# A two-layer trunk with retention, latent attention and routed experts: residual stream and norms with tokens on the partitions, output projections with tokens as the stationary side

## The chip, the cores and the metric

The kernel runs on one core of a Trainium2 chip. The metric is the device time of one execution, in microseconds (us). The engines work from their own instruction streams and meet at semaphores: TensorE multiplies (in the profile PE, and PEld for loading the stationary operand), ScalarE is ACT, VectorE is DVE, GpSimd is POOL, and SyncE (SP) issues most loads. On-chip memory is SBUF (128 partitions) and PSUM, where TensorE writes; GpSimd has no operand in PSUM here.

## What is computed

512 prompt tokens and 8 sample tokens (one each of 8 sequences, with cached past) go through two layers of width D = 1024. The sample tokens use their own modulation.

```python
for l in range(DEPTH):                                  # 2
    sh1, sc1, g1, sh2, sc2, g2 = jnp.split(c_silu @ w_ada[l] + b_ada[l], 6, axis=-1)
    if l == N_A_LAYERS:                                 # ahead of layer 1
        ckv, kpe = mla_kv_stream(x, c_silu, ...)        # modulated norm of x, down projection
    h = modulate(rmsnorm(x, norm_mix_g[l]), sh1, sc1)   # h * (1 + scale) + shift
    if l < N_A_LAYERS:
        y, s_new = retention_mixer(h, ...)              # 4 heads of 256, ends in @ ret_w_out
    else:
        y = mla_out(attend(q_lat, q_pe, ckv, kpe), w_uv, w_o)   # 8 heads of 128
    x = x + g1[:, None, :] * y
    h = modulate(rmsnorm(x, norm_ffn_g[l]), sh2, sc2)
    x = x + g2[:, None, :] * moe_ffn(h, ...)            # 16 experts, top 2, plus one shared expert
return rmsnorm(x, final_norm_g), states, ckv, kpe
```

All of it is in float32. The outputs are the two results y_p and y_s, the retention states, and the latent rows with their rotary keys.

## The kernel before

The order on every engine is written out by hand, one Python block per engine, and is the order of the program. PSUM groups are handed from TensorE to the engine that empties them (`claim` and `taken` on TensorE, `grp` and the counter `freed` on the reader). Weights of 1 to 2 MB go through `wring`, six slots that SyncE refills in program order as each is released (`load`, `used`, `free_slot`); inside the expert loops eight places are used, the two extra in other tiles. `arena` is a scratch tile cut up differently in every stage.

The residual stream is `xT`, with features on the partitions: [128, 8, 2, 260], eight feature tiles, two halves of 256 prompt tokens and 4 sample tokens. Every projection is `project` (matmuls at L454): a 128x128 block of the weight is stationary, 260 columns of tokens move. So the output projections (four retention heads "y", then "mo" for layer 1, and the shared expert's down projection "sd") give eight groups each, feature tile by feature tile, and `residual` on VectorE (L1515 to L1518) adds each to `xT` with the gate as a scalar per partition.

A norm (`norm_sum` on TensorE, `norm` on ScalarE and VectorE) squares `xT` on ScalarE (L1171), sums over the partitions by matmuls with a matrix of ones (L454, 128x260; for the two norms ahead of the experts GpSimd adds six of the tiles first, L1991), takes the root on ScalarE (L1175) and the reciprocal on VectorE (L1483), scales each feature tile on VectorE (L1486) and shifts it on ScalarE (L1185). The experts' input is needed with tokens on the partitions, so TensorE turns it (L722), ScalarE copies it and its queue stores it to DRAM (`h_rows`), from where GpSimd gathers rows for the experts.

The expert loop handles units of 64 routed rows. Five of the eight shared-down groups stand inside it, between experts:

```python
SHARED_AFTER = (3, 6, 9, 11, 13)
```

and three behind it. Then the experts' rows are gathered from DRAM by GpSimd (L2053), two per token; ScalarE weighs the first (L1290), VectorE adds the second (L1773), TensorE turns the sum (L866), and VectorE adds it to `xT` with the gate (L1792). Behind the last layer comes the final norm, then transposes on TensorE (L1106), copies and stores by ScalarE (L1404).

At the start the tokens are loaded as rows, turned on TensorE (L560) and copied to `xT`; the first norm follows, then the first modulation vectors ("ada": strips of 32 rows, four beside each other on TensorE), then the first query projection.

## Time and profile before

| what | value |
|---|---|
| median of three runs | 1696.29 us (1695.8 to 1696.33) |
| profiled execution, its own time | 1697.38 us |
| its span | 1695.8 us |
| TensorE busy | 1574.8 us, 93% |
| VectorE, ScalarE, GpSimd busy | 470.9, 310.1, 209.2 us |
| read from and written to DRAM | 349.36 and 32.77 MB, 225 GB/s over the span |
| granted TensorE clock, mean | 0.958 |

Times in the trace are counted from the start of the span. A group of the trace is named by the line of the kernel; where a helper records everything (L454 is `mm`), the names of the tiles tell groups apart. An idle time stands with the instruction that follows it, and with what released it.

### The profile page before, as it was taken

The numbers are of one execution on the slowest core, as the hardware profiler recorded it, in microseconds if no ns is written. First come the engines' busy times: TensorE is split into PE (matmuls) and PEld (weight loads), VectorE is DVE, ScalarE is ACT, GpSimd is POOL, SyncE is SP. The second block draws the span as 40 slices with busy tenths as digits, with TensorE's granted clock in tenths as the row PEclk, the third lists the DMA queues.
The fourth block names the chain that finished last, engine by engine and source line by source line (L and its number), as shares of the span: only waits on it lengthen the run. The fifth ranks groups of instructions, "written<-read, shape, count | busy, mean of one in ns | idle before, by whom it ended". The sixth has DMA issues, their size and how long they took to land.

```text
span 1695.8 us, 30546 instructions
## 1 busy us (share of the span) xinstructions
PE 1574.8 (93%) x12491; PEld 1176.6 (69%) x12491; DVE 470.9 (28%) x1218; ACT 310.1 (18%) x606; POOL 209.2 (12%) x305
## 2 busy tenths in 40 slices
PE   6999999999989999999975989998989999999975
PEld 4777868768657877777654866555868777777754
DVE  2413234042264101011115545554133011101125
ACT  2111020110133011111103413222041111111113
POOL 0200000000010311111112131000102111111130
PEclk9999999999999999999996989999989999999986
DMA  9938266483495399799975131001741789999941
GB/s 356 379 127 279 100 211 220 148 292 135 162 371 195 105 370 359 271 363 384 390 246 207 47 111 46 8 25 54 294 150 51 259 306 343 361 328 384 385 163 68
DMA packets 209687, 383.94 MB, mean 226 GB/s; under 512 B 31023, under 2 KB 78053, under 8 KB 209454
## 3 DMA queue, kind: packets, MB, share of 16 engines
q1 hardware_dynamic: 161492, 325.36, 53.2%
q0 software_dynamic: 35392, 40.28, 7.3%
q10 hardware_dynamic: 12698, 16.75, 2.9%
q8 instruction: 84, 1.38, 0.3%
q14 instruction: 21, 0.17, 0.0%
HBM read 349.36 MB, written 32.77 MB: 225 GB/s over the span
## 4 chain that ended last, share of the span: by engine, by line
PE 83%; DVE 7%; DMA 7%; ACT 2%; issue 1%; POOL 0%; DVEq 0%; SPq 0%; POOLq 0%; ACTq 0%
PE PS L454 77%; DMA wring<-moe_w_up 3%; PE PS L788 2%; PE PS L802 1%; DMA y_rows<-arena 1%; DVE xT L1792 1%; DVE hT L1486 1%; DVE rs L1483 1%; DMA arena<-y_rows,didx 1%; PE PS L498 1%; DVE wring L1865 1%; DMA arena<-x_sample 1%; PE PS L1067 1%; DVE arena L1773 1%; DMA wring<-mla_w_o 0%
## 5 line engine op out<-in xcount | busy, mean ns | idle before, releaser
L454 PE MATMUL PS<-wring,arena 128*64 128x128 f32 (+4 forms) x5648 | 421.8, 312 | 11.7 <-DMA wring<-moe_w_up 8.2
L454 PE MATMUL PS<-hT,wring 128*128 128x260 f32 (+2 forms) x1696 | 371.0, 385 | 13.0 <-ACT hT L1185 10.0
L454 PEld LDWEIGHTS PS<-wring,arena 128*64 128x64 f32 (+2 forms) x5648 | 304.2, 135 | 112.1 <-issue 87.9
L454 PEld LDWEIGHTS PS<-hT,wring 128*128 128x128 f32 (+1 forms) x1696 | 314.5, 190 | 66.6 <-issue 17.0
L1135 ACT ACTIVATE arena<-PS 128x512 f32<-128x512 f32 (+4 forms) x132 | 86.6, 659 | 574.2 <-PE PS L454 416.4
L454 PE MATMUL PS<-arena 128*64 128x128 f32 (+7 forms) x1296 | 160.9, 342 | 2.8 <-DVE arena L1579 1.3
L454 PEld LDWEIGHTS PS<-arena 128*64 128x64 f32 (+2 forms) x1296 | 113.3, 161 | 50.0 <-issue 35.6
L1749 DVE TENSOR_TENSOR arena<-arena,PS 128x128 f32<-128x128 f32 x92 | 26.5, 289 | 361.0 <-PE PS L454 361.0
L454 PE MATMUL PS<-arena,wring 128*128 128x260 f32 (+1 forms) x448 | 96.8, 397 | 0.7 <-DVE arena L1833 0.7
L454 PEld LDWEIGHTS PS<-arena,wring 128*128 128x128 f32 (+1 forms) x448 | 78.4, 187 | 17.7 <-issue 5.2
L1265 ACT ACTIVATE arena<-PS 128x128 f32<-128x128 f32 x92 | 25.5, 278 | 252.5 <-PE PS L454 252.5
L454 PE MATMUL PS<-arena,hT 128*128 128x260 f32 x256 | 59.3, 387 | 2.8 <-ACT arena L1135 2.8
L454 PEld LDWEIGHTS PS<-arena,hT 128*128 128x128 f32 x256 | 47.6, 190 | 19.4 <-issue 8.1
L2043 POOL DMA_DIRECT2D y_rows<-arena x46 | 40.1, 871 | 138.7 <-ACT arena L1135 114.8
L1970 POOL DMA_DIRECT2D wring<-cache_kpe x64 | 34.5, 539 | 176.1 <-issue 104.5
L454 PE MATMUL PS<-wring,hT 128*128 128x256 f32 x256 | 55.9, 379 | 0.0
L1515 DVE TENSOR_TENSOR tmp<-PS,mod 128x8 f32<-128x8 f32 x56 | 9.3, 166 | 167.1 <-PE PS L454 167.0
L2028 POOL DMA_INDIRECT arena<-h_rows,idxc x50 | 49.7, 994 | 41.5 <-POOL idxc L2024 40.2
L1751 DVE COPY arena<-PS 128x128 f32<-128x128 f32 x92 | 26.9, 292 | 96.2 <-PE PS L802 96.2
L454 PE MATMUL PS<-wring,csT 128*32 128x512 f32 x448 | 53.6, 597 | 0.0
L454 PEld LDWEIGHTS PS<-wring,hT 128*128 128x128 f32 x256 | 48.6, 190 | 6.6
L2024 POOL COPY idxc<-idx 128x1 int32 (+1 forms) x50 | 9.1, 183 | 348.3 <-PE PS L788 337.8
(278 smaller groups left out, 1393.4 us busy)
## 6 DMA issues: line engine op xcount, KB each, us to landing
wring<-w_ada SPq DMA_DIRECT2D x24, 2048.0 KB, 13.5
wring<-moe_w_gate SPq DMA_DIRECT2D x24, 2048.0 KB, 16.1
wring<-moe_w_up SPq DMA_DIRECT2D x24, 2048.0 KB, 19.8
wring<-moe_w_down SPq DMA_DIRECT2D x24, 2048.0 KB, 17.2
wring<-ret_w_in SPq DMA_DIRECT2D x16, 1024.0 KB, 8.1
y_rows<-arena POOLq DMA_DIRECT2D x62, 256.0 KB, 12.2
wring<-state_ret SPq DMA_DIRECT2D x8, 1024.0 KB, 11.9
out_state_s<-wring ACTq DMA_DIRECT2D x8, 1024.0 KB, 11.0
```

Of the source, the lines that this page charges most:

```text
L454: return pe.matmul(out, lhsT=lhsT, rhs=rhs, start=start, stop=stop)
L498: last = pe.transpose(g[:, c * P:(c + 1) * P], apart[:, u % 2, c * P:(c + 1) * P], ident)
L788: last = pe.transpose(psT[:, j * P:(j + 1) * P], rows[:, j * P:(j + 1) * P], ident)
L802: pe.transpose(psX[:, c * P:(c + 1) * P], hid[:, c * P:(c + 1) * P], ident).then_inc(s["ht_done"], 1)
L1067: last = pe.transpose(g[:, at + j * P:at + (j + 1) * P], pr_[:, TRI[i] + j * P:TRI[i] + (j + 1) * P], ident)
L1135: cp = lambda o, i, **k: act.activation(o, i, ACT.Copy, **k)
L1265: act.activation(sg[:, c * P:(c + 1) * P], psG[:, c * P:(c + 1) * P], ACT.Silu).then_inc(s["sg_ready"], 1)
L1749: tt(hid[:, part], sg[:, part], psU[:, part], ALU.mult).then_inc(s["hid_ready"], 1)
L1751: dve.tensor_copy(hidT[:, c, :], psX[:, part]).then_inc(s["hidT_ready"], 1)
L1970: eng.dma_start(w[:, bass.ds(pg * (LAT + ROPE) + at, width)], A[cache][bass.ds(page, 1)].rearrange("a p c -> p (a c)")).then_inc(landed_se ...
L2028: pool.indirect_dma_start(out=rows, out_offset=None, in_=h_dram[l].rearrange("t (h c) -> (t h) c", h=2), in_offset=bass.IndirectOffsetOnAx ...
L2043: pool.dma_start(y_units[bass.ds(b, 1)].rearrange("a h t c -> (a h) t c"), yout[u]).then_inc(s["stored"][u], 16)
```

## The change

The residual stream becomes `xk` ("x_tokens"), [128, 4, 1024], with tokens on the partitions; the eight sample tokens stay feature-major in `xs`. With that:

- Output projections (`out_rows`): for each of four tiles of 128 tokens the token tile is stationary and the weight moves, 512 columns at a time (two halves into one group). The samples are done apart, as strips of 32 rows (`samples_out`), turned back (`turn_samples`) and added (`add_samples`). Layer 1's projection needs both halves of its weight from its first strips on.
- Gates, scales and shifts now vary along the row. They are turned into rows on TensorE (`turn_mods`), stored to DRAM (`put_mods`, tensor `mod_rows`), and loaded into all 128 partitions by DMA (`mod_row`, 512 KB in SBUF each): layer 0's first gate with every head's weights, the rows A (scale) and B (shift) and layer 1's first gate by GpSimd's queue, the second gates by SyncE's after routing, and the final gain behind layer 1's loop.
- Residual: VectorE multiplies a tile out of PSUM by the gate row and adds it (`residual`, `x_add`).
- Norm: ScalarE squares a tile with its sum in the same instruction and takes the root, one number per token. Ahead of the experts VectorE multiplies by the inverse root and row A, GpSimd adds row B, the rows go to DRAM as they are, and TensorE turns them for the projections. At the start and ahead of layer 1 the tiles are scaled by the inverse root as rows, turned, and modulated per feature, shared by ScalarE and VectorE.
- Combine: the gathered rows stay rows; VectorE gates tiles 0 and 2 and GpSimd tiles 1 and 3, and VectorE adds them. The result leaves as rows by SyncE's queue, with no transposes.
- Three shared-down groups stand inside the loop, five and the samples' strips behind it. The first shared gate group is done by halves of the tokens, and a matrix of 1/256 becomes ones with the factor in a VectorE instruction.

On TensorE, from the last head's output projection to the router and the first shared group. `wring` holds the weights, `arena` the tokens (before: moving; after: stationary), `y_samples` the samples, `rw` the router. Before:

```order
L454 MATMUL PS<-arena,wring 128x260 x32
L498 MATMUL PS<-shape_tables_sb,apart 128x128 x4
L454 MATMUL PS<-hT,shape_tables_sb 128x260 x4
L722 MATMUL PS<-shape_tables_sb,hT 128x128 x32
L722 MATMUL PS<-shape_tables_sb,h_samples 8x128 x8
L454 MATMUL PS<-hT,rw 32x260 x16
L454 MATMUL PS<-hT,wring 128x260 x16
```

After:

```order
L480 MATMUL PS<-wring,y_samples 32x256 x8
L480 MATMUL PS<-wring,arena 128x512 x4
L587 MATMUL PS<-shape_tables_sb,arena 128x128 x2
L480 MATMUL PS<-wring,arena 128x512 x4
L480 MATMUL PS<-tmp,shape_tables_sb 128x64
L480 MATMUL PS<-wring,arena 128x512 x8
L532 MATMUL PS<-shape_tables_sb,apart 128x128 x4
L571 MATMUL PS<-shape_tables_sb,arena 128x128 x16
L480 MATMUL PS<-hT,wring 128x260 x8
L571 MATMUL PS<-shape_tables_sb,arena 128x128 x16
L480 MATMUL PS<-hT,rw 32x260 x16
```

The projection's 32 matmuls of 260 columns became strips and 16 of 512 columns in four token tiles, with the samples' two transposes and their sum of squares between tiles. The products with ones are gone, and half a shared gate group stands between the turning of the first two tiles and that of the last two, which also comes ahead of the router.

On VectorE, in the combine behind layer 0's expert loop. Before, from the fourth tile's combine to the samples', with the combine at L1773 and the addition at L1792:

```order
L1773 SCALAR_TENSOR_TENSOR arena<-wring,arena 128x1024
L1792 SCALAR_TENSOR_TENSOR xT<-PS,mod,xT 128x128 x8
L1773 SCALAR_TENSOR_TENSOR arena<-wring,arena 8x1024
L1792 SCALAR_TENSOR_TENSOR xT<-PS,mod,xT 128x128 x8
L1796 TENSOR_TENSOR arena<-PS,mod 128x64
L1798 TENSOR_TENSOR xT<-xT,arena 128x16x4
L1472 SCALAR_TENSOR_TENSOR acol<-mod,cols 128x72
```

After, from the first tile's combine to the second's addition, with the combine at L2029, a gate at L2034, the addition at L1695 and the reciprocal of a tile's root at L2070:

```order
L2029 SCALAR_TENSOR_TENSOR wring<-wring,arena 128x1024
L2034 TENSOR_TENSOR wring<-wring,arena 128x1024
L1695 TENSOR_TENSOR x_tokens<-x_tokens,wring 128x1024
L2029 SCALAR_TENSOR_TENSOR wring<-wring,arena 128x1024
L2029 SCALAR_TENSOR_TENSOR wring<-wring,arena 8x1024
L2046 TENSOR_TENSOR tmp<-PS,mod 128x64
L2049 TENSOR_TENSOR x_samples<-x_samples,tmp 128x64
L1658 TENSOR_TENSOR tmp<-x_samples 128x64
L2029 SCALAR_TENSOR_TENSOR wring<-wring,arena 128x1024
L2070 RECIPROCAL x_rms<-x_rms 128x1
L1695 TENSOR_TENSOR x_tokens<-x_tokens,wring 128x1024
```

Before, each tile's combine was followed, over a transpose on TensorE, by its eight additions; now a gate stands there, for the first tile on VectorE itself, for the second on GpSimd, with three combines ahead of its addition.

On GpSimd, from the norm ahead of layer 0's experts to the first gather of rows. Before, the sums of squares:

```order
L1991 TENSOR_TENSOR hT<-hT 128x520 x6
L2001 DMA slot_table<-arena 34x64
L2008 DMA slot_table<-shape_tables_sb,didx 2176x1 x10
L2013 DMA arena<-slot_table 34x64 x2
L2024 COPY idxc<-idx 128x1
L2028 DMA arena<-h_rows,idxc 128x512
```

After, the two broadcast loads of rows A and B, and the four shifts:

```order
L2298 DMA arena<-mod_rows 128x1024
L2299 DMA arena<-mod_rows 128x1024
L2306 ISA
L2306 TENSOR_TENSOR arena<-arena 128x1024 x4
L2311 DMA slot_table<-arena 34x64
L2318 DMA slot_table<-shape_tables_sb,didx 2176x1 x10
L2323 DMA arena<-slot_table 34x64 x2
L2334 COPY idxc<-idx 128x1
```

The six additions of squares became four shifts of a whole tile, behind two loads on the same queue; two gates follow the gathers at the end of the loop.

The core of the diff:

```diff
-SHARED_AFTER = (3, 6, 9, 11, 13)
...
+SHARED_AFTER = (3, 7, 11)
...
+        xk = sb("x_tokens", [P, 4, D])
+        xs = sb("x_samples", [P, DT, NS])
...
+        def mod_row(name):
+            return mr_dram[MROW[name]:MROW[name] + 8, :].rearrange("(a t) n -> a (t n)", a=1).broadcast_to([P, D])
...
+            def samples_out(name, lhs, rhs):
+                g = flat(claim(name, "act", 1))
+                for k in range(len(lhs)):
+                    for j in range(4):
+                        last = mm(g[32 * j:32 * j + 32, 0:RD], lhs[k], rhs(k, j), k == 0, k == len(lhs) - 1)
+                last.then_inc(group_done, 1)
...
+            def out_rows(names, lhs, rhs, samples_lhs, samples_rhs, extra):
+                samples_out(names("ys"), samples_lhs, samples_rhs)
+                for i in range(4):
+                    g = claim(names(i), "dve")
+                    for n in range(2):
+                        for k in range(len(samples_lhs)):
+                            last = mm(g[:, n, :], lhs(k, i), rhs(k, n), k == 0, k == len(samples_lhs) - 1)
                     last.then_inc(group_done, 1)
...
+                    if i == 0:
+                        turn_samples(names("yst"), names("ys"), ysb)
+                    if i == 1 and extra:
+                        sum_samples()
...
-                w = load(("wout", h), [(lambda w: w3(w, 2, D), ktile(A["ret_w_out"][0][h * RD:(h + 1) * RD]))])
+                w = load(("wout", h), [(lambda w: w3(w, 2, D), ktile(A["ret_w_out"][0][h * RD:(h + 1) * RD])),
+                                       (lambda w: w[:, 2 * D:3 * D], mod_row(("g1", 0)))])
                 w = w3(w, 2, D)
                 pe.wait_ge(y_ready, h + 1)
-                for t in range(DT):
-                    project(("y", h, t), "dve", [w[:, k, t * P:(t + 1) * P] for k in range(2)],
-                            [yT[:, k, :, :] for k in range(2)])
+                out_rows(lambda n: ("y", h, n), lambda k, i: yT[:, k, i // 2, (i % 2) * P:(i % 2) * P + P],
+                         lambda k, n: w[:, k, n * 512:(n + 1) * 512], [ysT[:, k, :] for k in range(2)],
+                         lambda k, j: w[:, k, j * RD:(j + 1) * RD], h == RH - 1)
...
+                    i, n = t // 2, t % 2
+                    for k in range(FT):
+                        last = mm(g, shT[:, k, i // 2, (i % 2) * P:(i % 2) * P + P], w[:, k, n * 512:(n + 1) * 512],
+                                  k == 0, k == FT - 1)
...
+            wo = [w3(load(("wo", c), [(lambda w: w3(w, DT, 512), ktile(A["mla_w_o"][0][:, c * 512:(c + 1) * 512]))]),
+                     DT, 512) for c in range(2)]
+            out_rows(lambda n: ("mo", n), lambda k, i: hT[:, k, i // 2, (i % 2) * P:(i % 2) * P + P],
+                     lambda k, n: wo[n][:, k, :], [csT[:, k, :] for k in range(MH)],
+                     lambda k, j: wo[j // 2][:, k, (j % 2) * RD:(j % 2) * RD + RD], True)
...
+            def root_of_tile(i, junk, need):
+                act.wait_ge(x_tile, need)
+                link(act.activation(junk, xk[:, i, :], ACT.Square, accum_out=ssq[:, i:i + 1]))
+                act.activation(rstd[:, i:i + 1], ssq[:, i:i + 1], ACT.Sqrt, scale=1 / D, bias=cst("eps")).then_inc(root_ready, 1)
...
+            def x_add(i, cols_, what):
+                xt[0] += 1
+                tt(xk[:, i, cols_], xk[:, i, cols_], what, ALU.add).then_inc(x_tile, 1)
...
+            def residual(name, i, row):
+                g = flat(grp(name))
+                settled_x()
+                tt(tmpx, g, row, ALU.mult).then_inc(freed, 1)
+                settled("x")
+                x_add(i, slice(0, D), tmpx)
...
+            def scale_row(l, i):
+                dve.wait_ge(root_ready, 1 + 8 * l + i + 1)
+                link(dve.reciprocal(rstd[:, i:i + 1], rstd[:, i:i + 1]))
+                stt(hk[:, i, :], xk[:, i, :], rstd[:, i:i + 1], rowA, ALU.mult, ALU.mult).then_inc(hk_scaled, 1)
...
+            def gate_here(l, i):
+                y2 = y_pair(l, i)[1]
+                link(tt(y2, y2, g2row, ALU.mult))
...
+            def combined(l, i):
+                if i % 2:
+                    dve.wait_ge(L[l]["gated"], 2 * l + i // 2 + 1)
+                x_add(i, slice(0, D), y_pair(l, i)[1])
...
+            def put_out(i):
+                dve.wait_ge(root_ready, 13 + i + 1)
+                if i == 0:
+                    dve.wait_ge(L[1]["g2_in"], 32)
+                link(dve.reciprocal(rstd[:, i:i + 1], rstd[:, i:i + 1]))
+                stt(y_pair(1, i)[0], xk[:, i, :], rstd[:, i:i + 1], gfin_row(), ALU.mult, ALU.mult).then_inc(out_ready, 1)
...
+            def shift_rows(l):
+                pool.wait_ge(ab_in, 32 * (l + 1))
+                for i in range(4):
+                    pool.wait_ge(hk_scaled, 4 * l + i + 1)
+                    pool.tensor_tensor(hk[:, i, :], hk[:, i, :], rowB, ALU.add).then_inc(hk_ready, 1)
```

## Rows read from the trace of the kernel before

**Rows 1.** The page: busy shares, chain by engine, one costly group, one DMA issue.

```profile
PE 1574.8 (93%) x12491; PEld 1176.6 (69%) x12491; DVE 470.9 (28%) x1218; ACT 310.1 (18%) x606; POOL 209.2 (12%) x305
PE 83%; DVE 7%; DMA 7%; ACT 2%; issue 1%; POOL 0%; DVEq 0%; SPq 0%; POOLq 0%; ACTq 0%
L454 PE MATMUL PS<-wring,csT 128*32 128x512 f32 x448 | 53.6, 597 | 0.0
y_rows<-arena POOLq DMA_DIRECT2D x62, 256.0 KB, 12.2
```

**Rows 2.** Busy time by stretch: us, then each engine's, TensorE clock, DMA share, GB/s.

```profile
1328.00:1630.00 302.00, 301.40 (x3674) 224.66 (x3670) 32.83 (x111) 41.42 (x96) 48.97 (x72) 1.00 0.94 340
1630.00:1696.00 66.00, 38.75 (x160) 29.72 (x160) 28.80 (x70) 17.88 (x22) 11.32 (x11) 0.72 0.29 102
```

**Rows 3.** TensorE in order of time, start: start us, us, work, idle before.

```profile
20.77 10.26 PE L454 MATMUL PS<-hT,shape_tables_sb 128*128 128x260 f32 x32 [1.16 <-ACT hT L1171]
45.82 30.73 PE L454 MATMUL PS<-hT,wring 128*128 128x260 f32 x128 [4.96 <-ACT hT L1185]
```

**Rows 4.** TensorE in order of time, last head to shared experts.

```profile
483.64 14.19 PE L454 MATMUL PS<-arena,wring 128*128 128x260 f32 x64
531.04 4.33 PE L454 MATMUL PS<-hT,wring 128*128 128x260 f32 x19
```

**Rows 5.** TensorE in order of time, start of the latent query projection.

```profile
951.10 7.28 PE L454 MATMUL PS<-arena,wring 128*128 128x260 f32 x32
```

**Rows 6.** TensorE in order of time, layer 1's output projection, norm, loop.

```profile
1187.98 57.74 PE L454 MATMUL PS<-hT,wring 128*128 128x260 f32 x256 [0.61 <-DMA wring<-mla_w_o]
1274.97 14.19 PE L454 MATMUL PS<-hT,wring 128*128 128x260 f32 x64
1602.47 3.77 PE L454 MATMUL PS<-arena,hT 128*128 128x260 f32 x16
```

**Rows 7.** TensorE, then ScalarE's DMA queue, in order of time, tail.

```profile
1631.33 10.76 PE L454 MATMUL PS<-arena,hT 128*128 128x260 f32 x48 [1.39 <-ACT arena L1135]
1649.04 1.97 PE L866 MATMUL PS<-shape_tables_sb,arena 128*128 128x128 f32 x8 [6.96 <-DVE arena L1773]
1693.63 0.53 ACTq L1404 DMA_DIRECT2D out_y_s<-arena  x1
```

**Rows 8.** TensorE in order of time, wide matmuls: strips, then down-projection.

```profile
113.47 1.92 PE L454 MATMUL PS<-wring,csT 128*32 128x512 f32 x16
871.39 3.65 PE L454 MATMUL PS<-wring,arena 128*64 128x512 f32 x16
```

**Rows 9.** VectorE by form: count, busy us, mean ns.

```profile
L1773 DVE SCALAR_TENSOR_TENSOR arena<-wring,arena 128x1024 f32<-128x1024 f32 x4 | 5.1, 1285 | 0.9 <-DVE xT L1792 0.9
L1559 DVE TENSOR_TENSOR arena<-arena 128x512 f32<-128x512 f32 x16 | 11.0, 688 | 0.3
```

**Rows 10.** ScalarE by form: count, busy us, mean ns.

```profile
L1135 ACT ACTIVATE arena<-PS 128x1024 f32<-128x1024 f32 x18 | 18.3, 1021 | 221.6 <-PE PS L454 204.6 <-PE PS L1106 9.3 <-DMA h_rows<-arena 6.4
```

**Rows 11.** All engines in order of time, 492.5 to 496 us.

```profile
493.38 1.28 POOL L1991 TENSOR_TENSOR hT<-hT 128x520 f32<-128x520 f32 x1 [0.84 <-ACT hT L1171]
493.48 1.22 DVE L1518 TENSOR_TENSOR xT<-xT,tmp 128x8 f32<-128x8 f32 x1
495.47 0.16 DVE L1518 TENSOR_TENSOR xT<-xT,tmp 128x8 f32<-128x8 f32 x1
```

**Rows 12.** SyncE's DMA queue in order of time, last head.

```profile
477.01 0.38 SPq L2166 DMA_DIRECT2D wring<-ret_w_out  x1
```

**Rows 13.** The tile ret_w_out's loads.

```profile
DMA to landing us min/median/max: 5.1/8.5/9.4
```

**Rows 14.** TensorE's waits in layer 0's loop: us, times, longest.

```profile
PE PS L454 <- DMA wring<-moe_w_up: 8.2, 3, 4.1
```

**Rows 15.** The tile mla_w_o's loads.

```profile
L2166 SPq DMA_DIRECT2D wring<-mla_w_o x2: 410/492/574, 1179.5 to 1180.0; - x2
DMA to landing us min/median/max: 8.2/11.3/14.4
```

811 lines of the change are left out of this document (505 added, 306 removed).

## The prediction

> **What bounds the kernel now.** I read the page's busy shares and the chain that ended last first. The reader is to see TensorE busy 93% of the span and holding 83% of the chain, with VectorE and DMA at 7% each [rows 1]: time can be won only where TensorE waits or does less. Then the busy time by stretch [rows 2]: the second expert loop leaves TensorE no gap (301.40 of 302 us), but behind it comes a tail of 66 us with TensorE busy for 38.75. Then TensorE in order of time at each seam that the change touches: the start [rows 3], the last head's output projection up to the first shared-expert work [rows 4], the latent query projection behind the first loop [rows 5], the second layer's output projection and norm [rows 6], the tail [rows 7]. Last the prices of single instructions [rows 8 to 11] and what the trace says of loads [rows 12 to 15].
>
> The span is 1695.8 us; that execution took 1697.4, 1.1 above the median of 1696.3. I sum against 1697.4 and take the 1.1 off at the end. 0.2%, 3.4 us, is about what a measurement can tell from no change.
>
> **The change part by part**
>
> *Price of a matmul.* An fp32 matmul shows as two records. With 260 columns, 64 records take 14.19 us, 0.222 each [rows 4]. With 512 columns and half the rows, two side by side, 16 take 3.65, so 0.228 for 512 columns; strips, four side by side, take 1.92 for 16 [rows 8]. I price a 512-column record of the full array at 0.432, in proportion to its columns and the 0.222, and 16 strip records of 256 columns at 0.86 to 0.96.
>
> *Heads 0 to 2.* Each output projection took 14.19. It becomes 32 records of 512 columns (13.8), 16 strip records (0.86) and two transposes (0.3): 14.95, +0.75. The transposes of modulation rows between heads add 0.6. 3 x 0.75 + 0.6 = **+2.9**. The gate row makes each 1 MB load 512 KB longer; the last head's was issued at 477.01 [rows 12] and needed at 483.64 [rows 4]: **+0.5**, between 0 (it lands with the weights) and 4 (half of the longest landing, 9.4 [rows 13], on the path).
>
> *Start.* The sum of squares on TensorE, 10.26, goes [rows 3]. In its place ScalarE squares and then scales four token tiles before TensorE turns them, eight instructions of 1.02 [rows 10] or a little more, which with a table load and the turns eats about 7 of the 10: modulation 3.1 earlier. TensorE's 4.96 of wait for modulation [rows 3] shrinks by 2, since ScalarE and VectorE now share it in one instruction per column block. And the first query projection took 30.73 for 128 records, where 0.222 each gives 28.4: its stall of 2.3 in the middle goes. **-7.4**, between -5 and -10 (the modulation's weights or its arithmetic decide).
>
> *Last head to the shared experts, layer 0.* Before, from the projection's start to the first "up" group: 531.04 - 483.64 = 47.4 [rows 4]. Now, counted from that start: tiles end at 4.3, 8.4, 12.0 and 15.5. For each, VectorE makes a product out of PSUM and an addition (1.33 each, twice the 0.69 of 512 columns less a start [rows 9]), ScalarE a square, VectorE the scaled row (1.28 [rows 9]), GpSimd the addition of row B. GpSimd's 128x1024 addition isn't in the trace; 128x520 took 1.28 [rows 11], so 2.5. Beside such an instruction VectorE's 128x8 addition, both inputs in SBUF, took 1.22, and 0.16 a moment later [rows 11]: it stands still until GpSimd is done. This falls three times on VectorE's chain, so the last tile is shifted at 31.7 instead of 28. ScalarE copies the first transposed tiles only behind the fourth tile's square, at 25.5; half a gate group (3.6), two turns, copies, router (2.0) and the other half follow, and the "up" group starts at 43.9: **-3.5**; -7 if nothing stands still.
>
> The Trainium skill, page "SBUF — State Buffer", section "Who interferes with whom", says that a VectorE instruction with two SBUF inputs contends with a GpSimd instruction that reads SBUF, the shared ports being an exclusive lock. This speaks against shifts and gates on GpSimd, and the 1.22 against 0.16 agrees with it. By that rule the sum is the -27 below; without it the first rival's -38.
>
> *Layer 0's loop.* Five shared-down groups stood in each loop (3.77 as recorded [rows 6]; 48 records in 10.76 [rows 7], so 3.6 apiece); now three, of 8 records, 3.46. That removes 5 x 3.6 - 3 x 3.46 = 7.6 of TensorE work. In this loop TensorE waits three times for expert weights, 8.2 in all [rows 14], so work taken away ahead of them becomes wait: **-1.7**, between 0 and -3.5. Transposing the next modulation rows costs **+0.6**. SP's new load of the gate row stands behind a wait for routing, but the expert loads queued behind it wait for the first experts anyway.
>
> *End of loop 0 to the latent queries.* The loop's last group ends at 871.39 + 3.65 = 875.0 [rows 8], the query projection starts at 951.1 [rows 5]: 76.1. Now five shared-down groups and sample strips (17.3 + 1.7) stand there instead of 10.76, in the gap where TensorE waited for stores and gathers; VectorE adds the last one at 23.5 behind the loop and only then combines. Per tile: combine 1.28, gate, addition 1.36 each; gates of tiles 1 and 3 on GpSimd, 2.5. Additions end at 27.5, 34.6, 37.3 and 43.9 (samples and norm work between them). The second tile's transposed copy is out at 44.5, the first half of the latent projection runs from 47.7 to 54.9, two turns, copies and modulation follow, the second half runs from 62.3 to 69.5, the narrow key strips take 7.2: 76.7. **+0.6**; -4 without standing still, +5 if each GpSimd gate lies on VectorE's path whole.
>
> *Output projection and norm, layer 1.* It began 0.61 after its wait for the first half of wo, and took 57.74 [rows 6]. Now the first strips need both halves; these landed 8.2 and 14.4 after issues 0.5 apart [rows 15]: 6.7 later. Strips 3.4, tiles 128 x 0.432 = 55.3, transposes 0.6: 59.3, +1.6. From its end to the "up" group: 1274.97 - 1245.7 = 29.2, of which 0.6 is recorded overlap [rows 6]; now product, addition, square, scale, shift 8.1, then half a gate group, turns, copies, router, other half: 22.2, -6.4. Together **+1.9**; -4 if wo comes with less delay.
>
> *Layer 1's loop.* No wait shows [rows 2], so 7.6 less work is **-7.6**.
>
> *Tail.* The loop ended 1.39 before 1631.33, at 1629.9 [rows 7]; 1695.8 - 1629.9 = 65.8. Now the last shared-down group ends at 20.4 and is added at 22.4; VectorE does four combines (1.28), two gates and four additions (1.36), four output products (1.28), small things between: 46 if nothing stands still, about 3 more where GpSimd's two gates (2.5) stand against VectorE's additions. The row leaves and the kernel ends 3.4 later (2.2 behind the last, smaller one now [rows 7]): 52.4. The transposes of combined tiles, the sums, the norm's products and the final transposes are gone. **-13.4**; -16.4 with nothing standing still, -8 if both gates are paid in full and the last tile is late.
>
> Sum: +2.9 +0.5 -7.4 -3.5 -1.7 +0.6 +0.6 +1.9 -7.6 -13.4 = -27.1. 1697.4 - 27.1 - 1.1 = **1669**. With the terms' bounds taken as independent it lies in 1660 to 1680.
>
> **The rivals**
>
> *Nothing stands still (chance 0.17).* If VectorE and GpSimd don't hinder each other, three terms become -7, -4 and -16.4, 11 more: 1658. For: GpSimd has six instructions of this kind a layer, and a gap may lie ahead of each. Against: the stretched rows [rows 11].
>
> *Gains eaten, still faster (0.20).* The second loop moves 340 GB/s with a DMA share of 0.94 [rows 2]. With 7.6 less TensorE work it may become the loads': that -7.6 is lost, and 3 of the start's to its own loads: -16.5, 1680. Against: it waits for no load now.
>
> *Broadcast rows come late, slower than before (0.06).* A gate row is 4 KB of DRAM spread over 128 partitions; no load like it is in the trace. The place is the last head, 6.6 after its issue, then rows A and B and the second layer's rows. Nearest row: 256 KB of expert rows into DRAM lands in 12.2 [rows 1], so 512 KB in up to 24, 18 more than the cover. It decides from 27 late in sum: the last head's row and rows A and B at 18 each would give 1669 + 54 = 1723. Against: 1 MB of weights lands in 8.5 at the median [rows 13].
>
> *512 columns cost their recorded length (0.02).* A strip record of 512 columns shows 0.597 [rows 1]. At that, the 4 x 32 + 128 + 16 x 8 = 384 records of the full array cost 0.165 more each, +63: 1732. Against: 16 such records pass in 1.92 [rows 8].
>
> *No effect (0.03).* Gains and losses cancel.
>
> **How the numbers follow.** The forecast 0.52, the rivals 0.17, 0.20, 0.06, 0.02, 0.03. Faster 0.89; within 0.2% 0.03; slower 0.08. The range takes in the first two rivals with some room, 1655 to 1688; the forecast's own is 1660 to 1680.
>
> **What the profile after would show.** No 260-column products with ones at the norms; the first query projection at 38 to 41; 43 to 45 us from the last head's projection to the "up" group, and VectorE additions of 2 us or more beside GpSimd's; a wait of 6 to 7 for wo; the second loop in 294; 19 us of shared-down groups behind each loop; 52 us from the second loop's end. It is wrong if the second loop waits for weights, a head's projection grows by more than 1 us, or the tail stays above 57.

## The result, and the profile after

| what | before | after |
|---|---|---|
| median of four runs | 1696.05 us (1695.74 to 1696.33) | 1680.38 us (1677.84 to 1681.26) |
| ratio | | 0.9911, interval 0.9897 to 0.9926 |
| profiled execution, its span | 1697.38, 1695.8 us | 1677.84, 1676.2 us |
| granted TensorE clock, mean | 0.958 | 0.959 |

The change is faster by 0.9%. The forecast was 1669. The sign is right and the wider range (1655 to 1688) holds the result, but the forecast's own range ended at 1680, and the size is off by 11 us. The profiled execution is the shortest of the four and 19.6 shorter in span than the one before, where the working gave 27.1.

Three lines of the page after answer to [rows 1]: span, busy time of each engine, and the chain that ended last by engine.

```profile
span 1676.2 us, 29758 instructions
PE 1535.4 (92%) x12153; PEld 1078.3 (64%) x12153; DVE 472.4 (28%) x1066; ACT 303.3 (18%) x587; POOL 227.1 (14%) x310
PE 81%; DMA 7%; DVE 7%; SPq 2%; issue 1%; ACT 1%; ACTq 0%; DVEq 0%
```

TensorE does 39.4 us less, but the span shrinks by half of that: the other half became waits. By stage, from the start of one piece of TensorE's work to the next, in the two profiled executions, with the prediction's terms put on the same stages (the 2.3 us of "stall" fall into the second, the first projection's length):

| stage | predicted | measured |
|---|---|---|
| start to the first query projection | -5.1 | -6.5 |
| from there to the last head's output projection | +1.1 | +7.1 |
| from there to the first "up" group | -3.5 | -4.0 |
| rest of the shared experts | 0 | +0.4 |
| layer 0's loop, with the modulation rows | -1.1 | -1.4 |
| end of loop 0 to the latent queries | +0.6 | +3.5 |
| attention | 0 | +1.3 |
| wait for wo | +6.7 | +6.9 |
| layer 1's projection and norm | -4.8 | -5.1 |
| layer 1's loop | -7.6 | -6.6 |
| tail | -13.4 | -15.2 |
| sum | -27.1 | -19.6 |

TensorE after, in order of time (columns as in [rows 3]): first projection, the last head to the "up" group, the two latent pieces behind loop 0, layer 1's output projection, a wait in loop 1, and the tail.

```profile
39.29 30.74 PE L480 MATMUL PS<-hT,wring 128*128 128x260 f32 x128 [3.50 <-DVE hT L1766]
...
484.26 1.69 PE L480 MATMUL PS<-wring,y_samples 128*32 128x256 f32 x16 [3.22 <-DMA wring<-mod_rows]
485.88 4.73 PE L480 MATMUL PS<-wring,arena 128*128 128x512 f32 x8
490.67 3.60 PE L480 MATMUL PS<-wring,arena 128*128 128x512 f32 x8
...
512.28 5.23 PE L480 MATMUL PS<-hT,wring 128*128 128x260 f32 x16 [4.68 <-ACT hT L1226]
...
527.66 2.58 PE L480 MATMUL PS<-hT,wring 128*128 128x260 f32 x11
...
917.67 9.13 PE L480 MATMUL PS<-hT,wring 128*128 128x260 f32 x32 [4.31 <-DVE hT L2076]
...
933.11 17.10 PE L480 MATMUL PS<-hT,wring 128*128 128x260 f32 x96 [4.56 <-DVE hT L2076]
950.14 5.09 PE L480 MATMUL PS<-arena,wring 128*128 128x260 f32 x22
...
1195.24 4.98 PE L480 MATMUL PS<-wring,csT 128*32 128x256 f32 x64 [7.55 <-DMA wring<-mla_w_o]
...
1615.29 1.97 PE L480 MATMUL PS<-wring,arena 128*64 128x128 f32 x32 [1.68 <-DMA wring<-moe_w_up]
...
1628.85 17.43 PE L480 MATMUL PS<-hT,arena 128*128 128x512 f32 x40
```

The reader is to see waits for loads at the last head (3.22) and ahead of layer 1's output projection (7.55), where [rows 4] has none and [rows 6] 0.61, and the same pieces at different speeds: the first tile's eight 512-column products take 4.73, the second's 3.60.

Stretches of the same trace (columns as in [rows 2]) give the granted clock, as a share of the higher level of 2.4 GHz, so that 0.50 is the level of 1.2: the first projection's start, the first tiles at the last head, the latent pieces, then loop 1 and the tail, which answer to [rows 2].

```profile
38.70:43.00 4.30, 3.71 (x9) 2.97 (x10) 1.74 (x6) 2.18 (x5) 1.88 (x4) 0.50 0.96 407
43.00:46.00 3.00, 3.00 (x13) 2.48 (x12) 0.00 (x0) 0.00 (x0) 3.00 (x6) 0.79 1.04 352
46.00:50.00 4.00, 4.00 (x20) 3.48 (x19) 0.90 (x2) 0.00 (x0) 3.88 (x8) 1.00 1.04 407
...
484.30:490.60 6.30, 6.30 (x26) 2.68 (x27) 0.00 (x0) 0.39 (x1) 0.00 (x0) 0.73 1.04 396
...
933.10:937.00 3.90, 3.90 (x9) 3.13 (x10) 0.00 (x0) 0.47 (x1) 0.00 (x0) 0.50 0.48 147
937.00:942.00 5.00, 5.00 (x20) 4.16 (x20) 0.00 (x0) 0.39 (x1) 0.00 (x0) 0.84 0.34 91
942.00:950.20 8.20, 8.20 (x70) 5.14 (x68) 0.00 (x0) 4.31 (x9) 0.00 (x0) 1.00 0.02 8
...
1329.60:1625.50 295.90, 294.21 (x3624) 214.87 (x3624) 31.93 (x102) 41.42 (x95) 49.08 (x72) 1.00 0.96 350
1626.00:1676.20 50.20, 23.09 (x92) 11.21 (x92) 29.83 (x38) 14.46 (x22) 16.86 (x13) 0.72 0.42 143
```

Behind these waits TensorE runs at the lower level first and comes back over some microseconds: that is what they cost besides their own length. Not every wait has that price: in the run with the earlier load (below) 2.46 of waiting is followed by 4.6 us at a granted clock of 1.00.

### The profile page after: what moved, and what is told of

It is laid out like the page before. It is cut to its first block, busy times and chain, and to the rows that moved or that the text cites. A ratio compares the mean times of both kernels' runs of the same rounds, so it can differ in the third digit from the quotient of the medians.

```text
span 1676.2 us, 29758 instructions
## 1 busy us (share of the span) xinstructions
PE 1535.4 (92%) x12153; PEld 1078.3 (64%) x12153; DVE 472.4 (28%) x1066; ACT 303.3 (18%) x587; POOL 227.1 (14%) x310
## 4 chain that ended last, share of the span: by engine, by line
PE 81%; DMA 7%; DVE 7%; SPq 2%; issue 1%; ACT 1%; ACTq 0%; DVEq 0%
PE PS L480 76%; DMA wring<-moe_w_up 4%; SPq L2422 2%; PE PS L872 1%; DMA wring<-w_ada 1%; PE PS L886 1%; DMA wring<-mla_w_o 1%; DVE wring L2029 1%; PE PS L532 1%; PE PS L1163 1%; DVE wring L2155 1%; DVE hT L2076 1%; DVE x_tokens L1695 0%; DVE arena L2241 0%; DMA wring<-mod_rows 0%
## 5 line engine op out<-in xcount | busy, mean ns | idle before, releaser
L480 PE MATMUL PS<-wring,arena 128*64 128x128 f32 (+5 forms) x5776 | 481.9, 320 | 17.4 <-DMA wring<-moe_w_up 11.9
L480 PEld LDWEIGHTS PS<-wring,arena 128*64 128x64 f32 (+3 forms) x5776 | 329.8, 137 | 148.9 <-issue 120.5
L480 PE MATMUL PS<-hT,wring 128*128 128x260 f32 (+2 forms) x1440 | 320.6, 389 | 21.3 <-ACT hT L1226 8.9
L480 PEld LDWEIGHTS PS<-hT,wring 128*128 128x128 f32 (+1 forms) x1440 | 269.2, 193 | 69.3 <-issue 22.2
L1226 ACT ACTIVATE arena<-PS 128x512 f32<-128x512 f32 (+6 forms) x133 | 80.7, 611 | 591.1 <-PE PS L480 358.3
L480 PE MATMUL PS<-wring,hT 128*128 128x256 f32 (+1 forms) x384 | 111.5, 450 | 0.0
L480 PE MATMUL PS<-wring,csT 128*32 128x512 f32 (+1 forms) x512 | 58.5, 582 | 8.1 <-DMA wring<-mla_w_o 7.5
L480 PE MATMUL PS<-hT,arena 128*128 128x512 f32 x128 | 57.1, 599 | 0.0
L480 PE MATMUL PS<-apart,arena 128*64 128x128 f32 (+3 forms) x240 | 41.9, 350 | 0.0
L480 PE MATMUL PS<-shape_tables_sb,arena 128*64 128x128 f32 (+1 forms) x528 | 41.2, 303 | 0.0
```

What stands on the lines that cost most here:

```text
L480: return pe.matmul(out, lhsT=lhsT, rhs=rhs, start=start, stop=stop)
L1226: cp = lambda o, i, **k: act.activation(o, i, ACT.Copy, **k)
```

## The experiments

Theory, once the traces were compared: the work taken off TensorE and VectorE is worth what was reckoned, new waits for transfers (last head, wo) take part of it back, with the slower TensorE behind each, and of the two only wo's was in the sum. Rivals: the row operations on VectorE and GpSimd cost more than reckoned, or moving the shared-down groups was a loss. The spread of the executions is some 10 us (the second batch of the same kernel, below), so each verdict goes by the stage that the edit touches, with the ratio beside it. Medians compare within one chip: the kernel before took 1698.41 beside the first four, 1696.53 beside the next four, 1696.78 and 1696.61 beside the last two pairs.

**The changed kernel again.** No edit.

> The changed kernel once more, nothing edited. Theory A: its executions differ by what the loads make of two late weights (the last head's projection and layer 1's output projection), so the times spread over 1677 to 1682 as before, median 1680, and a trace that is longer than the first one shows it in a longer wait for a load (expert weights, wo, or the gate row), with the same work on VectorE and TensorE. Rival: the spread is in the clock; then the waits are equal and TensorE's work itself is longer.

Measured: 1680.46 (1674.26 to 1683.98), ratio 0.989 (0.9869 to 0.991). Every stage lies within 1.4 us of the first profile; TensorE waits 3.50 for the last head's load, and from the end of attention to layer 1's projection 6.7 pass, 7.5 in the first profile. The times spread wider than the 1677 to 1682 expected. The profiled execution took 1677.86, as long as the first, so what makes one execution longer than another isn't settled by it.

**wo by halves.** The first token tile's product with the first half of wo comes first, then the samples' strips, which need both.

```diff
-out_rows(lambda n: ("mo", n), lambda k, i: hT[:, k, i // 2, (i % 2) * P:(i % 2) * P + P],
...
+wo = [load_wo(0)]
...
+g0 = claim(("mo", 0), "dve")
+mo_half(g0, 0, 0)
+wo.append(load_wo(1))
...
+mo_half(g0, 0, 1).then_inc(group_done, 1)
```

> Layer 1's output projection begins with the first token tile's first 512 columns, which need only the first half of wo; the samples' strips and the rest follow. Theory A: the 7.5 us of wait is the second half's landing and nothing else: the wait falls to about 0.5, the strips no longer run at the lower clock (4.98 becomes about 3.5), and the kernel is 7 to 8.5 us faster than the changed one: about 1672.5. Rival: the second half lands behind the first tile's half (6.9 us) or the expert loop's loads take it back: gain under 4.

Measured: 1671.03 (1670.17 to 1679.25), ratio 0.9853 (0.983 to 0.9875). TensorE at that place:

```profile
1187.41 8.64 PE L480 MATMUL PS<-wring,hT 128*128 128x512 f32 x16 [0.36 <-ACT csT L1248]
1195.99 3.66 PE L480 MATMUL PS<-wring,csT 128*32 128x256 f32 x64
```

The wait for the load is gone, and the strips, at full clock now, take 3.66 for 4.98. From the end of attention to the "up" group: 82.64 where the two profiles of the changed kernel have 89.43 and 89.73. The need for the second half, which landed 14.7 behind its issue in the changed kernel, cost 7, as theory A had it.

**The last head, first try: its gate row by another queue, ahead of the weights.**

```diff
-(lambda w: w[:, 2 * D:3 * D], mod_row(("g1", 0)))])
+(lambda w: w[:, 2 * D:3 * D], mod_row(("g1", 0)))][:1 if h == RH - 1 else 2])
...
+pool.dma_start(hk[:, 3, :], mod_row(("g1", 0))).then_inc(g1_last, 16)
 rows_in(0)
```

> The last head's gate row is loaded by GpSimd's queue ahead of rows A and B, 15 us earlier, instead of with its weights; the other heads stay. Theory A (the row is what is late): the 3.2 us of wait goes, the strips and the first tile no longer run at the lower clock (1.6 more), and the kernel is 4 to 5 us faster: about 1676. Rival B (the 1 MB of weights itself lands no earlier): the projection starts at 483 to 484 all the same, with the wait now named after ret_w_out, and the gain is under 1.5.

Measured: 1679.83 (1673.27 to 1680.78), ratio 0.9874 (0.9853 to 0.9895). TensorE, then SyncE's queue:

```profile
483.71 1.94 PE L480 MATMUL PS<-wring,y_samples 128*32 128x256 f32 x16 [2.99 <-DMA wring<-ret_w_out]
...
478.63 0.38 SPq L2496 DMA_DIRECT2D wring<-ret_w_out  x1
```

TensorE still waits 2.99, now for the weights themselves. From issue to start 5.08 passes, with the row 6.76 (477.50 to 484.26): by these two profiles the row costs 1.7, and the rest is that the load goes out late. That is the rival. On GpSimd's queue the row lay beside the store of the head's states, and SyncE's wait for that store, ahead of the load, grew to 17.8 (16.3 in the changed kernel): the third try takes that up.

**Second try: the load earlier.** One unit of modulation strips (its weights ride in the same ring) moves behind the projection, so that ret_w_out takes the slot ahead.

```diff
-fill(1 + LATE_UNITS * (h == RH - 1))
+fill(1 + (LATE_UNITS - 1) * (h == RH - 1))
...
```

> The last of the modulation's strip groups (kv_w_ada) is done behind the last head's output projection instead of ahead of it, on all three engines; with that its 2 MB load, and not the projection's 1 MB, takes the ring slot that is held until the last head's states are stored. Theory A (that slot sets when the projection's weights can be issued, 477 to 479 in every run so far, with or without the gate row): they are issued well ahead, the 3.2 to 3.8 us of wait is gone, the projection starts at 477.5 to 479, and the strips behind it fall into TensorE's idle time at the norm: the up group starts 4 to 6 us earlier, about 522 to 523.5, and the kernel is 4 to 6 us faster than the changed one. Rival (the load itself or the engines' other queue is the limit): the projection starts at 482 or later, and the strips add 2 us: no gain.

Measured: 1677.46 (1673.17 to 1677.69), ratio 0.9878 (0.9861 to 0.9894). The load goes out at 462.50 and is no longer waited for. TensorE, then the last two VectorE instructions ahead of it:

```profile
481.90 1.07 PE L480 MATMUL PS<-wring,y_samples 128*32 128x256 f32 x16 [2.46 <-issue]
...
481.57 0.22 DVE L1847 SCALAR_TENSOR_TENSOR y_samples<-arena,cols 128x8 f32<-128x8 f32 x1
481.71 0.30 DVE L1634 TENSOR_REDUCE asum<-PS 128x36 f32<-128x144 f32 x1
```

By these times TensorE waits 2.46 for the head's own normed output, which VectorE ends at 481.79. Counted from the last head's projection of 256 columns (406.22 in the changed kernel's profile; the expectations below speak of it, wrongly, as its first product with the states), the projection starts at 75.6, where the changed kernel's two profiles have 78.0 and 78.3: 2.4 to 2.7 gained. In this execution one piece of the head ran 1.7 slower than in those two (last section), so I estimate the edit itself at about 4, the low end of what was expected; the run with three edits (below), where that piece was fast, starts 73.9 behind the same point, 4.1 to 4.4 gained. The bound is then VectorE.

**Third try: what makes the slot late.** In the changed kernel the slot holds the states of the last head's samples until they are stored; SyncE waited 16.3 for that store, before the change 13.1. GpSimd issues rows A and B (512 KB each) at 463.7, beside that store. Here it issues them when the last but one modulation strip is turned.

```diff
-pool.wait_ge(group_done, group_no[("os", RH - 1)] + 1)
+pool.wait_ge(group_done, group_no[("at", ADA_UNITS - 2)] + 1)
 rows_in(0)
```

> GpSimd issues the loads of rows A and B of layer 0 when the last but one transposed modulation strip is done (about 480.5) and no longer when the last head's sample states are read (463.7). Nothing else differs from the changed kernel. In the changed kernel SyncE waited 16.3 us for the last head's states to be stored before it could issue the last output projection's load (before the change: 13.1). Theory A: rows A and B, issued at 463.7, lie beside that store and lengthen it; without them the wait falls to 13 to 14, the load goes out 2.5 to 3 earlier as seen from TensorE's own work, and the projection starts 75.5 to 76 us after the last head's first product with its states (78.0 to 78.4 in four runs of kernels with that part unchanged) with under 1 us of wait for its load. Rows A and B then land at 489 to 492, ahead of their first use 12.6 us behind the projection's start; stage gain 2 to 3 us, in all 1676 to 1679 where the changed kernel takes 1680. Theory B: the 2 MB load of modulation weights that goes out just ahead of the store sets it; the wait stays at 16, the start stays at 78 and nothing is gained, or 1 to 3 are lost where rows A and B come late for the norm.

Measured: 1679.07 (1673.13 to 1682.15), ratio 0.9891 (0.9862 to 0.9921). SyncE's wait for the store, of the changed kernel and then of this one (total, times, longest):

```profile
SPq L2460 <- DMA out_state_s<-wring: 16.3, 1, 16.3
```

```profile
SPq L2460 <- DMA out_state_s<-wring: 12.7, 1, 12.7
```

TensorE in this run:

```profile
484.55 1.07 PE L480 MATMUL PS<-wring,y_samples 128*32 128x256 f32 x16
485.55 3.70 PE L480 MATMUL PS<-wring,arena 128*128 128x512 f32 x8
...
510.92 6.28 PE L480 MATMUL PS<-hT,wring 128*128 128x260 f32 x16 [5.55 <-ACT hT L1226]
```

No wait, full clock: the first pieces take 1.07 and 3.70 where they took 1.69 and 4.73. From the projection's start to the "up" group 42.7, against 43.4 and 44.7. The start lies 76.4 behind the same anchor (78.0, 78.3), although the slow piece cost 1.7 here too. The profiled execution is no shorter than the changed kernel's, 1680.6 us: all four heads had the slow piece, two there, and layer 0's loop took 292.4 for 290.1. Theory A holds for the stage; the total can't resolve it. The store's own landing says the same: its second half lands 12.9 behind its issue before the change, 13.4 and 14.5 with the rows later, 17.0 to 17.5 in eight profiles with rows A and B beside it, and 18.5 with the gate row there too. Theory B isn't excluded as a share: where the earlier load put 1 MB of weights and a gate row in place of the 2 MB of modulation weights, the store landed in 16.0 and 14.3 with rows A and B in their old place.

**ScalarE's order in the norm.** The fourth tile's square behind the copies of the first two turned tiles.

```diff
-for i in range(4):
+for i in range(3):
...
+root_of_tile(3, hk[:, 3, :], x_need)
```

> In both norms ahead of the experts ScalarE copies the first two transposed tiles ahead of the fourth tile's square instead of behind it. Theory A (that order, not GpSimd's shifts, sets when the first half of the shared gate can start): the first half starts 3 us earlier in both layers, the fourth tile's shift becomes the bound, and the up groups start 2 to 4 us earlier each: 5 to 7 us faster, about 1674. Rival (the last shift is already the bound, 516.1 in layer 0): under 1 us a layer.

Measured: 1678.93 (1673.38 to 1681.72), ratio 0.9871 (0.9849 to 0.9893). The half gate group comes sooner, and the router pays:

```profile
509.65 5.17 PE L480 MATMUL PS<-hT,wring 128*128 128x260 f32 x16 [1.21 <-ACT hT L1226]
...
517.02 1.09 PE L571 MATMUL PS<-shape_tables_sb,arena 128*128 128x128 f32 x8 [1.05 <-POOL arena L2307]
519.42 3.60 PE L480 MATMUL PS<-hT,rw 128*32 128x260 f32 x32 [1.31 <-ACT hT L1226]
```

The wait of 4.68 shrinks to 1.21, then TensorE waits for GpSimd's later shift, and the router's product takes 3.60 at a clock of 0.53, for 2.00 at 1.00. From the projection's start to the "up" group 42.9: 0.5 and 1.8 less than the two profiles of the changed kernel, and nothing in layer 1 (22.0 from the projection's end; 21.3 and 22.1). Expected were 2 to 4 a layer.

**Shifts on VectorE** instead of GpSimd.

```diff
+dve.wait_ge(hk_scaled, 4 * l + i + 1)
+tt(hk[:, i, :], hk[:, i, :], rowB, ALU.add).then_inc(hk_ready, 1)
...
-shift_rows(0)
...
-shift_rows(1)
```

> Row B added by VectorE behind its own scaling instead of by GpSimd, in both norms ahead of the experts; all else as changed. Theory A: VectorE gets 4 x 1.22 more, and loses the 0.75, 2.1, 1.9 and 2.0 that it stood still in layer 0; the rows of the last tile are ready at about 513 instead of 516, the fourth tile's addition stays near 508, so the first half of the shared gate starts within 1 us of 512.3, and the up group 0 to 2 us earlier; in layer 1 the last tile is shifted 1.1 earlier. In sum 0 to 3 us faster. Rival (GpSimd's help was real): the chain grows by some 4 us in layer 0 and 1 to 2 in layer 1.

Measured: 1678.94 (1676.56 to 1682.11), ratio 0.9903 (0.9888 to 0.9919). VectorE in the changed kernel, then in this one:

```profile
499.80 1.97 DVE L1695 TENSOR_TENSOR x_tokens<-x_tokens,arena 128x1024 f32<-128x1024 f32 x1
503.31 2.35 DVE L1679 TENSOR_TENSOR h_samples<-x_samples,x_sample_rms 128x64 f32<-128x64 f32 x1
510.54 3.16 DVE L1719 SCALAR_TENSOR_TENSOR arena<-x_tokens,x_rms,arena 128x1024 f32<-128x1024 f32 x1
```

```profile
498.83 1.23 DVE L1695 TENSOR_TENSOR x_tokens<-x_tokens,arena 128x1024 f32<-128x1024 f32 x1
502.86 0.23 DVE L1679 TENSOR_TENSOR h_samples<-x_samples,x_sample_rms 128x64 f32<-128x64 f32 x1
508.98 1.28 DVE L1719 SCALAR_TENSOR_TENSOR arena<-x_tokens,x_rms,arena 128x1024 f32<-128x1024 f32 x1
```

With GpSimd out of it the stretching is gone: 0.74, 2.12 and 1.88 less. Four shifts of 1.23 take its place, and the "up" group starts 45.0 behind the projection's start in layer 0 and 21.3 behind its end in layer 1, where the changed kernel has 43.4 to 44.7 and 21.3 to 22.1. The Trainium skill, page "SBUF — State Buffer", section "Who interferes with whom", treats the ports that VectorE and GpSimd share as an exclusive lock; the 2.35 against 0.23 for 64 columns agrees. Having the shifts on GpSimd is worth 0.3 to 1.6 in layer 0, no more than the two profiles of the changed kernel differ, and nothing in layer 1.

**Gates on VectorE** in the combine.

```diff
-dve.wait_ge(L[l]["gated"], 2 * l + i // 2 + 1)
+dve.wait_ge(L[l]["comb_ready"], 3 * l + i)
+gate_here(l, i)
...
-pool.tensor_tensor(y2, y2, g2row, ALU.mult).then_inc(s["gated"], 1)
```

> The gates of token tiles 1 and 3 done by VectorE instead of GpSimd, behind both loops; all else as changed. Theory A (VectorE stands still beside GpSimd): two gates more on VectorE cost 2 x 1.22 a layer, but its additions and products of 0.93, 2.83 and 3.02 us fall back to 0.23, 2.13 and 1.28: VectorE's chain is 0 to 1 us longer in layer 0, and shorter or equal (-0.5 to +0.5) in the tail. In sum the same within 1.5 us: what GpSimd takes over, VectorE pays by standing still. Rival (no lock, the long rows have another cause): the long rows stay long and the kernel is 2 to 5 us slower.

Measured: 1683.51 (1680.21 to 1686.47), ratio 0.9931 (0.9917 to 0.9944). End of loop 0 to the latent queries 80.65 (79.5 and 79.3 in the changed kernel's profiles), tail 50.85 (50.67, 50.8). GpSimd saves 1 in layer 0 and nothing behind layer 1. The long rows of VectorE fall back, as theory A had it; in the changed kernel, then in this one:

```profile
910.33 2.83 DVE L2076 TENSOR_SCALAR hT<-arena,acol,mod 128x128 f32<-128x128 f32 x8 [1.02 <-ACT arena L1226]
1664.83 3.02 DVE L2261 SCALAR_TENSOR_TENSOR wring<-x_tokens,x_rms,wring 128x1024 f32<-128x1024 f32 x1
```

```profile
909.66 2.14 DVE L2077 TENSOR_SCALAR hT<-arena,acol,mod 128x128 f32<-128x128 f32 x8 [1.02 <-ACT arena L1226]
1667.72 1.28 DVE L2262 SCALAR_TENSOR_TENSOR wring<-x_tokens,x_rms,wring 128x1024 f32<-128x1024 f32 x1
```

The median lies 3 above the changed kernel's, of which the two stages show 1; the rest isn't explained.

**Five shared-down groups in the loop,** as before the change, in layer 0 alone and then in both.

```diff
-SHARED_AFTER = (3, 7, 11)
+SHARED_AFTER = ((3, 6, 9, 11, 13), (3, 7, 11))
...
```

> The changed kernel with five shared-down groups inside layer 0's loop again (after experts 3, 6, 9, 11 and 13) and three behind it; layer 1 keeps three inside. Theory A: layer 0's loop waits for weights anyway, so two groups more there cost 0 to 2 us (loop end), while the combine behind it, which now starts only when the last shared group is added (894.0), starts with the gathered rows, at about 888.5: from the loop's end to the latent queries 74 to 75 instead of 79.4. Sum 3 to 5 us faster than the changed kernel. Rival: the gathered rows or GpSimd's gates set the combine, and the stretch stays at 78 or more: then it is 0 to 2 slower.

> Five groups inside both loops, as before the change, three behind each; all else as changed. Theory A: layer 1's loop never waits, so it grows by two groups, 6.9 us (its loads' waits of 1.7 go), to about 301; its tail, whose combine waits for the shared groups until 1648.2, shrinks by 3.5 to 4.5, from 50.7 to about 46.5. With layer 0 as in the run beside it: the two layers together 0 to 2 us faster than the changed kernel, and 2 to 4 slower than with five groups in layer 0 alone. Rival: the tail doesn't shrink (gathers set it): 4 to 6 slower than with layer 0 alone.

Measured: layer 0 alone 1684.32 (1682.93 to 1686.7), ratio 0.9932 (0.9919 to 0.9946); both 1683.96 (1681.46 to 1687.32), ratio 0.993 (0.9916 to 0.9943). With layer 0 alone, its loop takes 292.4 (290.1, 289.9) and the stage behind it 80.1: VectorE then stands waiting for the gathered rows.

```profile
894.85 1.28 DVE L2029 SCALAR_TENSOR_TENSOR wring<-wring,arena 128x1024 f32<-128x1024 f32 x1 [4.25 <-DMA wring<-y_rows,didx]
...
900.46 1.28 DVE L2029 SCALAR_TENSOR_TENSOR wring<-wring,arena 128x1024 f32<-128x1024 f32 x1 [1.81 <-DMA wring<-y_rows,didx]
```

In the changed kernel the combine starts 23.4 behind the loop without a wait for them; here 20.6. The combine starts 2.8 sooner and loses it to the second wait and to the samples' combine, which takes 3.31 beside GpSimd's gate. So the groups behind the loop fill the time of the gathers, the rival's reading, and theory A, that leaving them in the loop saves 4 to 5 behind it, falls. In layer 1 the loop is 301.6 for 295.9 and the tail 46.3 for 50.7: 1.3 worse on balance, where loop and tail of the kernels that leave them alone agree within 0.4. So moving the groups out of layer 1's loop was a gain of 1.3. For layer 0 the runs don't show one: its loop takes 288.3 to 292.4 in nine other kernels with three groups in it, and 292.1, with 79.1 behind it, where both layers have five.

**Two combinations.** First wo by halves, the earlier load and ScalarE's order:

> Three edits together: layer 1's output projection by halves, the last modulation strips behind the last head, and ScalarE's two copies ahead of the fourth tile's square. From the stages of the single runs: -7.3 (wo), -4 to -6 (strips), -1 to -1.5 (copies, layer 0 only; the clock takes it back in layer 1). Theory A: they lie in different stages and add up: 11 to 15 us faster than the changed kernel, about 1667, span 1662 to 1666. Rival: what is won before the first expert loop is lost in it to its loads (layer 0's loop waits 10 us for weights already): then only the 7.3 and half of the rest remain, about 1671.

Measured: 1673.34 (1671.52 to 1675.46), ratio 0.9865 (0.9849 to 0.9882). The projection starts 4.2 earlier than in the changed kernel's profile, at equal times up to 406 us; then the norm loses it again, 49.2 to the "up" group. TensorE, then VectorE:

```profile
512.38 6.80 PE L480 MATMUL PS<-hT,wring 128*128 128x260 f32 x16 [4.37 <-issue]
...
511.87 0.30 DVE L1657 TENSOR_REDUCE asum<-PS 128x36 f32<-128x144 f32 x1
```

The half gate group starts 0.2 behind VectorE's reduction, which empties a PSUM group of the moved strips, and which stands behind the fourth tile, now late itself. The same 0.2 separates 510.12 from 509.90 in the run with the earlier load alone. That the PSUM group is what TensorE waited for is read off these times and wasn't tried by itself. Theory A, that the gains add up, fails; the rival came near in size, but the loss lies at the norm and not in the loop.

Then wo by halves with rows A and B later:

> The same, with layer 1's output projection begun on the first half of its weight as in the run with halves. The two edits lie 700 us apart, so their gains should add: 7.3 by stage from the halves, and 2 to 3 at the last head if theory A of the run beside it holds, 0 or a loss if theory B does. Expected 1669 to 1672 by theory A, 1671 to 1675 by theory B; ratio to the kernel before 0.984 to 0.986 or 0.985 to 0.988.

Measured: 1666.25 (1663.08 to 1670.65), ratio 0.9836 (0.981 to 0.9862), the lowest of all, though its interval overlaps that of wo by halves alone. By stage both gains are kept. The wait for wo is gone (1179.38 to 1179.74), SyncE waits 13.8 for the store, and the last head's projection starts 75.8 behind its anchor with 0.94 of wait.

## Why the prediction was right in sign and 11 us too low

**Right, within 2 us a stage.** First the forecast, then the measured value: the norm ahead of the experts (-3.5, -4.0), layer 0's loop (-1.1, -1.4), the wait for wo (6.7, 6.9) and what follows it (-4.8, -5.1), layer 1's loop (-7.6, -6.6), the tail (-13.4, -15.2). Layer 0's loop is luck: it takes 288.3 to 292.4 in kernels that don't touch it, more than the term. The start was right in sum (-5.1 without the stall, -6.5) and not in its parts: the modulation starts 5.7 earlier, not 3.1, and TensorE's wait shrinks by 1.5, not 2. The price of 512-column products was right: 24 records of the full array in 10.46, 0.436 each, against 0.432. Of the rivals, "nothing stands still" is excluded by the stretched rows, and "gains eaten" came true in size, 1680, but not by its cause: the second loop waited 1.7 for one load and kept 6.6 of its 7.6; what was eaten was the start's gain, by the heads and the wait at the last of them.

**Its own signs of being wrong.** Of the three that it named, two came true, each by little: the second loop waits once for weights, 1.7, and an output projection grew by 1.03. The tail, at 50.7, didn't stay above 57.

**"Its stall of 2.3 in the middle goes": failed.** The first query projection takes 30.74 as it took 30.73. There was no stall; its first products run at a clock of 0.50 and 0.79 behind the wait ahead of them, before as after. 128 records at the price of a fast stage were the wrong yardstick for the first piece behind a gap.

**Heads 0 to 2, +2.9: mis-sized.** Take the stretches from one query projection to the next, and the last one up to its output projection, without the wait there. The profile after is longer in them by 0.9 (a turn of modulation rows is new there), 1.1 (an output projection), 2.3 (both) and 1.3 (an output projection), 5.6 in all, once the heads' slow piece (last section) is set equal. An output projection cost 1.03 more by its own records, not 0.75, and a turn about 1, not 0.3: TensorE waits 0.63 and 0.78 for VectorE ahead of it. The stage's +7.1 is this 5.6, less 1.7 for one slow piece fewer, and the 3.2 of the next point.

**Gate row of the last head, +0.5: failed.** The wait is 3.2, and the row itself is only 1.7 of the transfer. I had priced the load from its issue at 477.01 [rows 12] and let TensorE arrive earlier by other terms of the same sum, without asking what released the issue. It is the store of the states, and the broadcast rows A and B, which I had counted at nothing in that place, lie beside it and lengthen it (16.3 for 12.7). This wait and the longer heads used up what the faster start had brought; the restart at the lower clock (1.69 and 4.73 for 1.07 and 3.70) comes on top, in the next stage.

**End of loop 0 to the latent queries, +0.6: failed by the clock.** VectorE's chain ran as worked out: the first half of the latent projection starts 47.1 behind the loop (47.7 said), the second 62.5 (62.3). But I had priced halves and key strips at 7.2 apiece, as in an unbroken run. Behind waits of 4.3 and 4.6 they take 9.13 and 17.10. Before the change the same 128 records ran in one piece behind one wait and took 23.04, the two pieces now 26.2:

```profile
928.12 23.04 PE L454 MATMUL PS<-hT,wring 128*128 128x260 f32 x128 [5.07 <-ACT hT L1185]
```

**Not in the sum.** Attention, untouched, is 1.3 longer in this profile and between 236.3 and 240.3 in the others, and the median lies 2.5 above the profiled run.

## What to carry to other kernels

Here, taking work off the busiest engine brought what the next transfer allowed: before pricing a load by its own landing, find what releases its issue, and what else is issued beside that. Where an edit splits one run of matmuls in two, price the second piece at the clock behind a gap, not at that of a long run. And when a projection walks its weight in another order, check which half of the weight its first product needs: that alone was 7 us here.

## What the runs showed of the hardware that was not expected

Each head has 16 matmuls (32 records) that contract over a single row, the samples' keys times values. The set takes 4.84 us or about 6.5, once 8.13. The first head of the changed kernel, and of the run with gates on VectorE:

```profile
114.81 6.51 PE L480 MATMUL PS<-arena 1*128 1x256 f32 x32 [0.33 <-DVE arena L1807]
```

```profile
114.02 4.83 PE L480 MATMUL PS<-arena 1*128 1x256 f32 x32 [0.33 <-DVE arena L1807]
```

The granted clock over 116 to 122 us was 0.72 in the one and 1.00 in the other, with TensorE busy for all 6 us in both. What decides it isn't shown. Which heads are slow differs between executions of kernels that are alike there: three of four in the profile before, two after, none in the run with gates on VectorE, four in the run with late rows. At 1.7 each, four heads make up to 6.8 us, so this can be a good part of the spread of 10 us between executions, against which edits of 1 to 3 us show in a stage and not in the total. With one profile a kernel, that share isn't measured.

GpSimd pays for the sharing too: its gate took 3.31 where it started inside a VectorE combine, and 2.35 where VectorE came after it (899.10 and 908.94 in the changed kernel). Where the gate started first by 0.11, with five groups in layer 0's loop, it kept its 2.35 and the combine of the samples took 3.31. And a broadcast load of one 4 KB row to 128 partitions is no small load: 8.8 us at the median to landing, as the 1 MB loads of ret_w_in, and 18.8 at most, so here the rows hid only where nothing else was due.
